# Prefix tiles of a streaming encoder layer: half of a tile's scale and shift on VectorE, the next tile's norm sum behind the first key block in all tiles, x tiles loaded ahead of modulation slabs

## The edit

Three things. The last four of a tile's eight chunks of 128 channels are scaled and shifted by VectorE (`pre_hg`) instead of ScalarE, and `pz` waits for both. In tiles 3 to 6, `n1p` for the next tile moves from ahead of `pz` to behind the first key block, as it already stands in tiles 1 and 2, and the pieces of ScalarE and VectorE for the next two tiles are placed as in those; the sum for tile 4 is placed behind `pre_m` in tile 2. GpSimd waits for single x tiles between the slabs of w_ada, w_r, w_inb and the tables instead of once, for tile 3. Two counters of the split are merged into one and two memsets at the start lose their semaphore.

```diff
             def pz(t):
                 e.wait_ge(S("a_hgp"), t + 1)
+                e.wait_ge(S("d_hgp"), t + 1)
...
-                if t + 1 < NPT and t >= 3:
-                    n1p(t + 1)
                 pz(t)
...
-                    if b == 0 and t + 1 < NPT and t in (1, 2):
+                    if b == 0 and t > 0 and t + 1 < NPT:
                         n1p(t + 1)
...
-            def pre_pass(t, c0, c1):
+            def pre_pass(t):
...
-                for c in range(c0, c1):
+                for c in range(4):
                     i = act(hTp[t % 2][:, c, :], hTp[t % 2][:, c, :], AF.Identity, scale=gam[:, 0, 0, c:c + 1], bias=modT[:, c, 0:1])
...
             for t in range(NPT):
...
-                if nxt and t >= 3:
-                    pre_rs(t + 1)
                 pre_g(t)
-                if nxt2 and t >= 3:
-                    pre_sq(t + 2, 0)
-                    pre_sq(t + 2, 1)
...
                 for b in range(4):
                     pre_k(t, b)
-                    if late and nxt and b == 0:
+                    if t > 0 and nxt and b == 0:
                         pre_rs(t + 1)
-                    if late and nxt2 and b < 3:
+                    if t > 0 and nxt2 and b < 3:
                         pre_sq(t + 2, b)
...
-                    if nxt and not late:
-                        pre_pass(t + 1, 2 * b, 2 * b + 2)
-                if late and nxt:
-                    pre_pass(t + 1, 0, KC)
+                if nxt:
+                    pre_pass(t + 1)
...
+            def pre_hg(t):
+                e.wait_ge(S("d_hp"), 4 * t + 4)
+                if t == 0:
+                    e.wait_ge(S("d_gam"), 1)
+                for c in range(4, KC):
+                    ts(hTp[t % 2][:, c, :], hTp[t % 2][:, c, :], gam[:, 0, 0, c:c + 1], ALU.mult, "d_hgp" if c == KC - 1 else None, s2=modT[:, c, 0:1], op1=ALU.add)
...
             gammas(0, gn1T, 8)
+            pre_hg(0)
...
                 pre_z(t)
-                if nxt and t >= 3:
-                    pre_h(t + 1, 0)
-                    pre_h(t + 1, 1)
...
                 pre_nf(t)
-                if nxt2 and t > 0:
+                if t > 0 and t != 2 and nxt2:
                     pre_r(t + 2, 0)
...
                 pre_m(t)
-                if late and nxt:
+                if t == 2 and nxt2:
+                    pre_r(4, 0)
+                if t > 0 and nxt:
                     pre_h(t + 1, 2)
...
+                if nxt:
+                    pre_hg(t + 1)
                 pre_v(t, 0)
                 pre_v(t, 1)
...
-            e.wait_ge(S("ld_xr1"), 16 * (min(4, NPT) // 2))
-            for j in range(4, 8):
-                load_wa(j)
+            def x_in(t):
+                t = min(t, NPT - 1)
+                e.wait_ge(S("ld_xr%d" % (t % 2)), 16 * (t // 2 + 1))
+
+            x_in(3)
+            load_wa(4)
+            x_in(4)
+            load_wa(5)
+            load_wa(6)
+            x_in(5)
+            load_wa(7)
             e.dma_start(out=win[:, :, C_AK:NA], in_=wr_d).then_inc(S("ld_wr"), 16)
+            load_wa(8)
+            x_in(6)
             e.dma_start(out=win[:, :, NA:NIN], in_=winb_d).then_inc(S("ld_winb"), 16)
+            load_wa(9)
+            x_in(7)
             e.dma_start(out=tblA[:], in_=tblA_d).then_inc(S("ld_tbl"), 16)
             e.dma_start(out=tblB[:], in_=tblB_d).then_inc(S("ld_tbl"), 16)
-            for j in range(8, 12):
-                load_wa(j)
+            load_wa(10)
+            load_wa(11)
```

More of the change, by code:

```diff
@@ L680, in pre_rs @@
                 act(rsp[t % 2], rsp[t % 2], AF.Exp, "a_rsp", scale=-0.5)
-            def pre_pass(t, c0, c1):
[L683 to L686, removed]
-                for c in range(c0, c1):
+            def pre_pass(t):
[3 more added lines that the diff above has]
+                for c in range(4):
                     i = act(hTp[t % 2][:, c, :], hTp[t % 2][:, c, :], AF.Identity, scale=gam[:, 0, 0, c:c + 1], bias=modT[:, c, 0:1])
-                if c1 == KC:
-                    i.then_inc(S("a_hgp"), 1)
+                i.then_inc(S("a_hgp"), 1)
             def pre_g(t):
@@ L846, in scalar_program @@
             pre_rs(1)
-            pre_pass(0, 0, KC)
+            pre_pass(0)
             for t in range(NPT):
                 nxt, nxt2 = t + 1 < NPT, t + 2 < NPT
-                late = t in (1, 2)
-                if nxt and t >= 3:
-                    pre_rs(t + 1)
                 pre_g(t)
-                if nxt2 and t >= 3:
-                    pre_sq(t + 2, 0)
-                    pre_sq(t + 2, 1)
                 if not nxt:
@@ L871, in scalar_program @@
                         pre_e(t)
-                    if nxt and not late:
-                        pre_pass(t + 1, 2 * b, 2 * b + 2)
-                if late and nxt:
-                    pre_pass(t + 1, 0, KC)
+                if nxt:
+                    pre_pass(t + 1)
                 if nxt2:
-                    for b in range(0 if t == 0 else 3 if late else 2, 4):
+                    for b in range(0 if t == 0 else 3, 4):
                         pre_sq(t + 2, b)
@@ L978, in red @@
                 e.tensor_reduce(out=out, in_=a, axis=AX.X, op=op).then_inc(S(sem), 1)
-            nsp = {"d_s1": 0, "d_s2": 0}
+            nsp = {"n": 0}
             def split(dst, src, sem, done):
-                n = nsp[sem]
-                nsp[sem] = n + 3
+                n = nsp["n"]
+                nsp["n"] = n + 3
                 cp(dst[0], src, sem)
@@ L998, in r1 @@
                 e.wait_ge(S("d_q1"), i_ + 1)
-                split([rb1[:, s, 0:T] for s in range(3)], rs1[:, 0:T], "d_s1", "d_r1")
+                split([rb1[:, s, 0:T] for s in range(3)], rs1[:, 0:T], "d_sp", "d_r1")
             def h1(i_, x, dst, T):
@@ L1238, in r2 @@
                 e.wait_ge(S("d_q2"), k + 1)
-                split([rb2[:, s, 0:T] for s in range(3)], rs2[:, 0:T], "d_s2", "d_r2")
+                split([rb2[:, s, 0:T] for s in range(3)], rs2[:, 0:T], "d_sp", "d_r2")
             def h2(k):
@@ L1301, in vector_program @@
             e.memset(ones_b[:], 1.0)
-            e.memset(BM[:], 0.0).then_inc(S("d_gz"), 1)
-            e.memset(GA[:], 0.0).then_inc(S("d_gz"), 1)
-            e.wait_ge(S("d_gz"), 2)
+            e.memset(BM[:], 0.0)
+            e.memset(GA[:, 0:8], 0.0)
+            e.memset(GA[:, 12:128], 0.0)
             cp(GA[:, 8:12], C["stm"], "d_chp")
@@ L1329, in vector_program @@
             gammas(0, gn1T, 8)
+            pre_hg(0)
             for t in range(NPT):
                 nxt, nxt2 = t + 1 < NPT, t + 2 < NPT
-                late = t in (1, 2)
                 pre_z(t)
-                if nxt and t >= 3:
-                    pre_h(t + 1, 0)
-                    pre_h(t + 1, 1)
                 if not nxt:
                     r1(ni(0), TS)
-                if nxt and t == 1:
+                if t == 1:
                     pre_r(2, 2)
                     pre_r(2, 3)
-                if nxt and t == 2:
+                if t == 2 and nxt:
                     pre_r(3, 3)
@@ L1346, in vector_program @@
                     pre_chat(t - 1)
-                if nxt and t >= 3:
-                    pre_h(t + 1, 2)
-                    pre_h(t + 1, 3)
-                if late and nxt:
+                if t > 0 and nxt:
                     pre_h(t + 1, 0)
                 pre_nf(t)
-                if nxt2 and t > 0:
+                if t > 0 and t != 2 and nxt2:
                     pre_r(t + 2, 0)
-                if late and nxt:
+                if t > 0 and nxt:
                     pre_h(t + 1, 1)
                 pre_m(t)
-                if late and nxt:
+                if t == 2 and nxt2:
+                    pre_r(4, 0)
+                if t > 0 and nxt:
                     pre_h(t + 1, 2)
-                if nxt2 and t >= 3:
-                    pre_r(t + 2, 1)
                 pre_g(t)
-                if late and nxt:
+                if t > 0 and nxt:
                     pre_h(t + 1, 3)
-                if nxt2 and late:
+                if t > 0 and nxt2:
                     pre_r(t + 2, 1)
@@ L1375, in vector_program @@
                     h1(ni(1), x1v(1), hTk(1), 128)
-                if nxt2 and t > 0:
+                if t > 0 and nxt2:
                     pre_r(t + 2, 2)
                 pre_v(t, 2)
-                if nxt2 and t >= 3:
+                pre_v(t, 3)
+                if t > 1 and nxt2:
                     pre_r(t + 2, 3)
[L1381 to L1384, removed]
+                if t == 0:
                     pre_r(2, 0)
```

## The program it belongs to

```python
def trunk_layer(x, c, mixers, w_ada, b_ada, g_norm1, w_in, b_gates, ...):
    sh1, sc1, ga1, sh2, sc2, ga2 = ada_modulation(c, w_ada, b_ada, x.dtype)   # silu(c) @ w_ada + b_ada, in 6
    h = rmsnorm(x, g_norm1) * (1 + sc1) + sh1
    z = h @ w_in            # mLSTM q | k | v | o | i | f, attention q | k | v
    ...
    h_m, attn, state = mixers(mq, mk, mv, log_i, log_f, aq, ak, av, sinks)
    x = x + ga1 * (concat(h_m, attn) @ w_out)
    h2 = rmsnorm(x, g_norm2) * (1 + sc2) + sh2
    u = jnp.square(jax.nn.relu(h2 @ w_up))
    return x + ga2 * (u @ w_down), state

# mLSTM state, chunk by chunk, stabilised by a running maximum m:
#   c_new = w_old * c + sum_s w_src[s] * k[s] v[s]^T ;  n_new = w_old * n + sum_s w_src[s] * k[s]
```

## Where the time went without the edit

| what | value |
|---|---|
| median of three runs | 1825.98 us |
| the profiled execution's own time | 1828.84 us |
| its span on the slowest core (core 4) | 1827.3 us |
| span of the other cores | 1817.5 to 1827.1 us |
| busy: TensorE, VectorE, ScalarE | 92%, 56%, 45% |
| granted TensorE clock, mean | 0.966 of full speed |
| chain that ended last | TensorE 77%, DMA 9%, ScalarE 5%, VectorE 4% |

### Profiler output for the unedited kernel

One profiled execution on the slowest core, in us unless ns is written; L12 is line 12 of the kernel. 1 busy time (PEld: TensorE's weight loads), 2 busy tenths in 40 slices (PEclk: granted clock), 3 DMA queues, 4 the chain that ended last, 5 costly groups with the idle time before them and its releaser, 6 DMA issues.

```text
span 1827.3 us, 38861 instructions; the slowest of 8 cores (1817.5 to 1827.3 us)
## 1 busy us (share of the span) xinstructions
PE 1675.5 (92%) x13683; PEld 982.3 (54%) x13683; DVE 1016.2 (56%) x2805; ACT 814.8 (45%) x1532; POOL 96.8 (5%) x180
## 2 busy tenths in 40 slices
PE   1689977776999999999999999999999999999996
PEld 0345535665556555555565555555555555555443
DVE  4267656775655565556555655565556556554210
ACT  4577634553553355335533553455345434542210
POOL 2110011010000000000000000000000000000000
PEclk9999987887999999999999999999999999999998
DMA  9899768698334433343235333523353345224543
GB/s 193 194 202 214 162 103 218 126 200 230 105 105 128 152 130 105 128 153 125 105 128 165 113 105 128 173 105 105 128 174 106 105 132 169 92 88 150 175 152 124
DMA packets 49548, 260.11 MB, mean 142 GB/s; under 512 B 5712, under 2 KB 9712, under 8 KB 25680
## 3 DMA queue, kind: packets, MB, share of 16 engines
q1 hardware_dynamic: 25872, 172.79, 29.6%
q0 software_dynamic: 23488, 84.84, 21.2%
HBM read 260.99 MB, written 34.48 MB: 162 GB/s over the span
## 4 chain that ended last, share of the span: by engine, by line
PE 77%; DMA 9%; ACT 5%; DVE 4%; issue 4%; POOL 1%; DVEq 0%; ACTq 0%; POOLq 0%; SPq 0%
PE psp L499 24%; PE psp L477 20%; PE psp L242 14%; PE psp L461 6%; PE psp L328 6%; DMA sb_h2T<-w_ada 2%; DMA wdn_s<-sb_uT 2%; ACT sb_uT L629 2%; DMA wdn_s<-sb_fs 2%; ACT sb_PmA L629 1%; DMA sb_fs<-wup_s 1%; PE psp L441 1%; DMA sb_xr<-xp 1%; PE psp L429 1%; DMA sb_fs<-wdn_s 1%
## 5 line engine op out<-in xcount | busy, mean ns | idle before, releaser
L477 PE MATMUL psp<-sb_h2T,sb_fs 128*128 128x512 bf16 x2048 | 474.5, 380 | 7.6 <-DMA sb_fs<-wup_s 7.6
L499 PE MATMUL psp<-sb_uT,sb_fs 128*128 128x512 bf16 x2048 | 471.5, 379 | 0.9 <-DMA sb_fs<-wdn_s 0.8
L477 PEld LDWEIGHTS psp<-sb_h2T,sb_fs 128*128 128x128 bf16 x2048 | 192.4, 98 | 212.2 <-issue 13.6
L499 PEld LDWEIGHTS psp<-sb_uT,sb_fs 128*128 128x128 bf16 x2048 | 192.6, 98 | 206.7 <-issue 5.2
L968 DVE SCALAR_TENSOR_TENSOR sb_xr<-psp,sb_modT,sb_xr 128x128 f32<-128x128 f32 (+1 forms) x320 | 120.0, 425 | 290.2 <-PE psp L461 147.7
L629 ACT ACTIVATE sb_uT<-psp 128x512 bf16<-128x512 f32 x288 | 171.6, 596 | 242.4 <-PE psp L477 230.3
L242 PE MATMUL psp<-sb_win,sb_hT 128*128 128x512 bf16 (+3 forms) x1056 | 231.2, 364 | 19.1 <-ACT sb_PmA L629 18.5
L958 DVE TENSOR_TENSOR sb_uT<-sb_uT 128x512 bf16<-128x512 bf16 x256 | 108.2, 423 | 190.9 <-ACT sb_uT L629 188.7
L242 PEld LDWEIGHTS psp<-sb_win,sb_hT 128*128 128x128 bf16 (+1 forms) x1056 | 103.1, 100 | 127.2 <-issue 35.2
L629 ACT ACTIVATE sb_sq<-sb_xr 128x1024 f32<-128x1024 f32 x48 | 99.1, 2064 | 126.2 <-DVE sb_rs L978 95.5
L328 PE MATMUL psp<-sb_hT,sb_win 128*128 128x128 bf16 (+1 forms) x2112 | 126.5, 218 | 2.5 <-DVE sb_GA L958 2.5
(11 more groups left out here) (221 smaller groups left out, 1804.7 us busy)
## 6 DMA issues: line engine op xcount, KB each, us to landing
sb_fs<-wup_s SPq DMA_DIRECT2D x64, 1024.0 KB, 6.0
sb_fs<-wdn_s SPq DMA_DIRECT2D x64, 1024.0 KB, 6.5
sb_xr<-xp SPq DMA_DIRECT2D x8, 2048.0 KB, 14.1
sb_xb<-xmb SPq DMA_DIRECT2D x32, 512.0 KB, 8.6
ym<-sb_xr POOLq DMA_DIRECT2D x64, 256.0 KB, 5.7
sb_xr<-xm POOLq DMA_DIRECT2D x12, 1024.0 KB, 8.0
sb_fs<-w_ada POOLq DMA_DIRECT2D x24, 256.0 KB, 21.3
sb_h2T<-w_ada POOLq DMA_DIRECT2D x24, 256.0 KB, 26.2
```

Source lines behind the costliest of these rows:

```text
L477: i = e.matmul(pb, lhsT=fs[q % 2][:, kc, (s % 4) * 128:(s % 4 + 1) * 128], rhs=h2T[u % 2][:, kc, :], start=(kc == 0), stop=(kc == KC - 1))
L499: i = e.matmul(pb, lhsT=w[:, j, :], rhs=uT[:, j, :], start=(j == 0), stop=(j == 31))
```

## Timing with the edit

About level: a run takes 0.26% less time than it did.

The changed kernel takes 1821.85 us (median) against 1826.74 us for the kernel before, timed together. The ratio is 0.9974, with a 95% interval of 0.9964 to 0.9984: about 4.8 us faster, where 9 us had been forecast.

The account below looks back on a forecast made before the run. TensorE should run without a break in the prefix but waits on VectorE, ScalarE and x loads. Savings of 7.7, 4.4 and 1.1 us make 13.2; less 3 and 1, that leaves 9 us: 1817 us, range 1809 to 1824.

Parts of the forecast that it names:

- Tile 2 falls to 20.5 us, a gain of 7.7: Prefix, tile 2: 28.2 us falls to 20.5 as x 4 loads ahead of slabs and its sum follows the maximum; 7.7 us.
- Tiles 3 to 6 fall from 86.5 to 82.0 us, less 3 us for late sums: Prefix, tiles 3 to 6: norm sum no longer waits ahead of the gates, 4.4 us; sums and shared DMA cost 3 us.
- Slabs held back might arrive late: Prefix: TensorE waits for slabs of tiles 5 and 6 or w_inb by some 12 us, giving 1829 us; slower: chance 0.07.
- The split is worth 1.1 us at the start: Before the first gates: half of ScalarE's 5.74 us on VectorE saves 2.9 us, counted as 1.1 for late key weights.
- The main part begins earlier, and 1 us may be lost there: Main part, behind the prefix: it should simply begin earlier; another 1 us may be lost there.

## Looking back

### Why the prediction had the direction right and the size wrong

The forecast was 1817 us, 9 us faster; measured were 1821.85 us, 4.8 us faster, a ratio of 0.9974 (0.9964 to 0.9984). The direction held and the size did not. The main cause: the time saved in tile 2 of the prefix was lost again in tiles 3 to 6. There the new places make TensorE wait, through VectorE, for x tiles that are asked for late. In means over the cores, the change saved 8.6 us in tile 2 (28.5 to 19.9) and lost 7.9 us in tiles 3 to 6 (85.0 to 92.9), from gates to gates; the norm sum of tile 4, which the change carries from tile 2 into tile 3, is 1.2 us of both. What the changed kernel keeps hangs on the split of scale and shift: with all of it back on ScalarE the changed kernel took 0.9998 of before.

- **Tile 2 falls to 20.5 us, a gain of 7.7.** Right: it took 19.9 us. The reason was only partly right. The prediction gave it to x tile 4 going ahead of the weight slabs and to the sum of that tile standing behind the stabiliser's maximum. With the new order of loads alone in the old kernel the tile took 26.8 us and the kernel 1.0004 of before. In the changed kernel with the old order of loads, x 4 was late again and the tile still took 20.1 us. What shortened it most were the places of the pieces in tiles 3 to 6: with those put back the norm sum of tile 4 stood ahead of the gates again, waited 3.26 us for VectorE, and tile 2 took 24.8 us, so they are 4.9 of the 8.6 us. No run parts the other 3.7 us between the sum behind the maximum and the rest.
- **Tiles 3 to 6 fall from 86.5 to 82.0 us, less 3 us for late sums.** This is the step that failed: on the mean of the cores they grew by 6.7 us, from 86.2 to 92.9 in the prediction's own count from the norm sum of tile 4 on, where a net 1.4 had been forecast as saved. The danger was named, VectorE's sum of the tile after next ahead of the maximum, but priced at 1 us a tile. The waits at the stabiliser's matmul were 0.81, 3.46 and 3.87 us in tiles 3, 4 and 5, and behind the long ones, on the core of the page, 32 matmuls took 8.77 instead of 7.08 us at a lower granted clock. The price was too low because the prediction did not ask when x 6 and x 7 would be requested. The multiplication that frees the buffer had moved with the norm sum, and the request for x 6 with it, from 7.8 to 18.0 us into the tile (16.3 to 18.0 over the cores). With that one sum moved behind the maximum the waits went, and tiles 3 to 5 fell from 72.5 to 66.2 us. With the sum left ahead and the pieces of tiles 3 to 6 in their old places, so that x 6 and x 7 are asked for 7.8 to 7.9 us into a tile, the waits in tiles 4 and 5 were 0.26 and 0.33 us, although the two loads took as long as in the changed kernel (14.6 and 15.7 us). So sharing the DMA engines with slabs, to which the prediction put part of its 1 us a tile, was not enough to make TensorE wait.
- **Slabs held back might arrive late.** The prediction had this only as the way to a slower kernel, and in the changed kernel no core waited for a slab. As soon as tiles 3 to 5 ran faster it showed: with that one sum moved behind the maximum, four of eight cores waited 2.4 to 5.6 us for slab 10 of w_ada, tile 6 took 25.1 instead of 20.5 us (the slab's wait is 1.8 us of that on the mean of the cores), and the kernel stayed at 0.9970 of before. With the old order of loads beside it no core waited for a slab and the kernel took 0.9928 of before (0.9900 to 0.9956), 1816.45 us. So the new order of loads, which the prediction counted on in tile 2, held the faster kernel back.
- **The split is worth 1.1 us at the start.** Too low. Four pieces on ScalarE took 2.93 us and four on VectorE 1.38, side by side, so TensorE's wait ahead of the first gates fell from 6.6 to 3.9 us on every core, nearly the full half of ScalarE's 5.74 us. The late landing of the key weights, for which 1.8 us had been taken off, cost next to nothing: in the changed kernel two of the eight cores waited for them, 0.53 and 0.27 us. ScalarE's shorter pass also brought the next squares forward in tiles 1 and 2. With only the split undone the changed kernel took 0.9998 of before (0.9977 to 1.0019, against 0.9964 to 0.9984 with it), and tile 7 began at 219.8 instead of 214.8 us: the smallest term of the forecast is the one that the measured gain hangs on. The split alone in the old kernel wasn't tried.
- **The main part begins earlier, and 1 us may be lost there.** It began 3.2 us earlier and lost nothing: what is left behind its first norm sum was 1592.1 us before and 1589.4 after, so 2.7 of the 5.9 us that the mean core gained lie there, and the forecast had no term for them. A rival for this part stands untested. The change also merges two counters that are used in the main part; the six kernels run that have them merged take 1587.1 to 1590.1 us there, and the two that haven't take 1592.1 and 1591.5.

The Trainium skill, page "VectorE: DVE Perf Modes", section "The perf-mode tier table (the rule you actually need)", puts a bf16 `tensor_scalar` in SBUF in its fourfold mode and a bf16 `tensor_tensor` in its twofold one. At the size used here the trace hardly shows it: one `tensor_scalar` of 128x512 lasts 0.41 us and one `tensor_tensor` of that size in the feed-forward part 0.42 us. Four `tensor_scalar` in a row take 1.38 us, 0.34 us each.

The Trainium skill, page "DMA: Bandwidth & Descriptors", section "Queues, rings and completion order", says that a DMA engine takes turns between the queues that have work for it. The trace agrees: w_inb was issued by GpSimd at 156.98 us and took 30.7 us to land, and x 7, issued by SyncE at 165.47, was there at 180.9, ahead of it. It took 15.4 us, where x 4 with less beside it took 8.9.

Open: what a load of x that is asked for late costs when nothing runs beside it, and what the request does by itself, as the run that put the pieces of tiles 3 to 6 back moved the squares and multiplications too. With the old order of loads in the changed kernel the waits in tiles 3 to 5 were 2.64, 2.84 and 3.17 us, with the new one 0.81, 3.46 and 3.87. Open too is which part of the 2.7 us behind the prefix is the clock and which the merged counters.

### What to carry to other kernels

When a piece of work is moved later, ask what it frees. Here VectorE's multiplication frees the x buffer, its new place asks for the load of two tiles on 10 us later in a tile, and a reduction that looked harmless ahead of a critical one passed that on. Price a removed wait over the whole chain of tiles and not at the place where it stands: five tiles together went from 113.5 to 112.8 us while one of them got 8.6 us shorter. And hold loads back only if their last user is far off: the DMA engines had room early (share 0.73 instead of 1.09) and were full when the last slabs were due (1.06 instead of 0.80), and in the kernel with the sum moved, undoing the holding back took the ratio from 0.9970 to 0.9928.

### What the runs showed of the hardware

- Waits of 3.4 and 3.9 us of TensorE at the stabiliser's matmul (changed kernel, core 2) cost 1.7 us more behind each: 32 matmuls in 8.77 us against 7.08 us. The granted clock was 0.60 over the first 3.9 us behind one of them, partly at the level of 1.2 GHz, and 1.00 behind the wait of 0.82 us in tile 3. A wait of 2.26 us at the same place on core 0 had no such tail (7.08 us), one of 4.90 us on core 3 had (8.42 us).
- A 2 MB load of x took 8.9 us from issue at a DMA share of 0.62 (x 4 in the changed kernel, issued at 98.47, seen landed by GpSimd at 107.35). It took 14.7 us beside w_r and slabs (x 6, 141.85 to 156.57, share 1.06) and 15.4 us beside w_inb and a slab (x 7, 165.47 to 180.90, share 1.03).
- Four scale-and-shift pieces of 128x512 bf16 take 1.38 us on VectorE and 2.93 us on ScalarE, so an even split leaves VectorE done in half of ScalarE's time.
